# Expert rows of V summed on TensorE through a diagonal of weights, and dealt to two engines by stage

## The chip, the cores and the metric

The kernel runs on one core of one Trainium2 chip. The metric is the device time of one execution in microseconds (us). In the profile's words PE is TensorE, DVE is VectorE, ACT is ScalarE, POOL is GpSimd and SP is SyncE, which issues the loads of weights.

## What is computed

Two blocks of a small transformer on 256 tokens of width 1024, all in float32. The second block has two layers and two streams, the context (`ctx`) and the sequence (`x`). What matters here is its feed-forward part, a product-key mixture of experts: each token picks 128 experts (8 heads of 16), reads one row of `u` and one row of `v` for each, and sums:

```python
def peer_ffn(x, w_q, sub_keys, u_emb, v_emb):
    ...
    def chunk(xc):
        q = (xc @ w_q).reshape(PEER_CHUNK, PEER_HEADS, 2, PEER_HALF)
        s = jnp.einsum('thid,hikd->thik', q, sub_keys).astype(jnp.float32)
        s1, i1 = lax.top_k(s[:, :, 0], PEER_TOPK)
        s2, i2 = lax.top_k(s[:, :, 1], PEER_TOPK)
        ...
        top_s, pos = lax.top_k(cand, PEER_TOPK)
        eidx = jnp.take_along_axis(cidx, pos, axis=-1)
        gate = jax.nn.softmax(top_s, axis=-1)
        u = u_emb[eidx]
        hid = jax.nn.gelu(jnp.einsum('td,thkd->thk', xc, u))
        wgt = (gate * hid.astype(jnp.float32)).astype(xc.dtype)
        return jnp.einsum('thk,thkd->td', wgt, v_emb[eidx])
```

It is used three times: on `ctx` and on `x` in layer 0, and on `x` in layer 1. Layer 1's mixer on `x` reads the result of layer 0 on `x`, and the keys and values of layer 1 on `ctx` read that of layer 0 on `ctx`.

## The kernel before

**Runs and tiles.** The three uses are run 0 (`ctx`, layer 0), run 1 (`x`, layer 0) and run 2 (`x`, layer 1). A run has two tiles t of 128 tokens, one token to a partition. In each tile one "row" is one gather: POOL issues an indirect DMA that brings, for each of the 128 tokens, its k-th expert's row of 1024 floats (128 x 4 KB, 512 KB in all) into one of the eight slots of `ring`. A tile needs 128 U rows, 128 V rows and one "gate" row (a row of the modulation), so a run has 514 rows and the kernel 1542.

**Who uses a row.** DVE uses every one, in `expert_rows`. A U row is multiplied by the token's vector `xn_peer` and summed along it, which gives one column of `hid` (L1325, with a read of the accumulator). A V row is multiplied by its weight and added to `acc` (L1331; the first of a tile at L1328). The gate row multiplies `acc` (L1335), and the product is added to the stream at L1338. After the last U row of a tile, `gelu_first` and `gelu_last` turn `hid` into the weights `wgt`, with an exponential on ACT between them; no V row of the tile can be used ahead of that. POOL issues the rows in one order, tile after tile: 128 U, 128 V, gate. Before it issues into a slot it waits until the row that had the slot is used (`slot_used`).

**Where DVE takes the rows.** All other DVE work goes through `D_`, which runs the operation and then, by a number for each stage (`PACE`), a row for so many operations; `beside` puts in more where DVE would wait for a matmul. `chosen` and `weighted` keep it from rows whose expert numbers or weights are not there yet.

**The order of the stages.** Mixer 0 (layer 0 on `ctx`), the choice of experts for run 0, the first block (attention "ab", then attention "c"), mixer 1 (layer 0 on `x`), choice for run 1, mixer 3 (only the keys and values of layer 1 on `ctx`), mixer 2 (layer 1 on `x`), choice for run 2. A choice is `mixed_norm` (reads the mixer's last product), then for each of two tiles four calls of `choose`, one for a group of two heads: 45 DVE operations, the last of which writes 32 expert numbers to `eidx` (L1840). All eight choices of a run come one after the other; the weights of the tile's rows (`gelu_first`) come after all of them. Run 0's rows go on beside the first block and mixer 1. Mixer 3 is in run 1's first tile of V rows, and mixer 2 can't start until run 1's last row is added, since it normalises that sum.

**TensorE in those stretches.** It computes the products of a stage with 128x512 matmuls that each have a weight load of their own (L420). In an attention it goes through units of (head or group of heads, tile): scores (L537 in "ab", L632 in "c", L671 in a mixer), transposes of the probabilities (L554, L679), values; the eight PSUM banks are four for the scores of two units and four that rotate. While rows run alone it has nothing to do.

## Time and profile before

| | us |
|---|---|
| median of 3 runs | 3917.76 |
| lowest and highest of them | 3910.81, 3925.49 |
| the profiled execution | 3921.26 |
| its span in the trace | 3919.5 |

| engine | busy us | share of the span |
|---|---|---|
| DVE | 2800.7 | 71% |
| PE | 1918.4 | 49% |
| POOL | 1865.8 | 48% |
| ACT | 402.3 | 10% |

The span is the traced part of the profiled execution; the profiled execution has 1.8 us around it. A share of busy time is an average over stages that are held up by different things, so what counts is the stretch: which engine or transfer ends last there. DMA shares are the mean busy share of the core's 16 DMA engines, and the granted clock of TensorE has two levels in this profile, 1.00 (2.4 GHz) and 0.50 (1.2 GHz); numbers between are means over a window.

### The profile page before, as it was taken

To read this page: it belongs to the slowest core of one execution; us is meant where nothing else is said; L and a number is where in the kernel's file an instruction comes from. 1 tells how busy PE (TensorE), PEld (TensorE's weight loads), DVE (VectorE), ACT (ScalarE), POOL (GpSimd) and SP (SyncE) were. 2 spreads that over 40 slices of the span, in tenths; PEclk is the share of its full clock that TensorE was granted. 3 is DMA by queue.
4 is the path that set the end of the run, shared out by engine and by line. 5 is a ranking of instruction groups with operands and counts; after the bars stand their busy time and mean duration, and the time that the engine had idled before them with its cause. 6 is when DMAs were issued, how large, how long until landed. Compare 5 with 4: busy or idle time off the path is not lost.

```text
span 3919.5 us, 27161 instructions
## 1 busy us (share of the span) xinstructions
PE 1918.4 (49%) x8842; PEld 1226.2 (31%) x8842; DVE 2800.7 (71%) x4787; ACT 402.3 (10%) x917; POOL 1865.8 (48%) x1556
## 2 busy tenths in 40 slices
PE   6899995386885698790014000029899800000000
PEld 3558484354532346470002000014475700000000
DVE  2322279945869977769997988975411699998898
ACT  1310110023211210010000000002300100000000
POOL 0000023423636766627746777740000377577776
PEclk8999997588786699995557555559999955555555
DMA  6744489967889899979859999963144588699999
GB/s 206 247 172 161 172 285 385 351 233 259 291 313 345 305 352 388 399 249 322 281 172 381 371 355 363 373 243 139 66 149 166 204 290 283 236 378 359 380 374 345
DMA packets 402329, 1111.67 MB, mean 284 GB/s; under 512 B 37139, under 2 KB 91603, under 8 KB 401420
## 3 DMA queue, kind: packets, MB, share of 16 engines
q0 software_dynamic: 223024, 811.71, 56.4%
q1 hardware_dynamic: 179164, 298.22, 21.7%
q8 instruction: 71, 1.16, 0.1%
q14 instruction: 70, 0.57, 0.0%
HBM read 1105.52 MB, written 4.29 MB: 283 GB/s over the span
## 4 chain that ended last, share of the span: by engine, by line
DVE 39%; PE 34%; POOL 12%; issue 8%; DMA 5%; ACT 2%; DVEq 0%; SPq 0%; ACTq 0%; POOLq 0%
PE PS L420 31%; DVE acc L1331 12%; DVE ring L1325 12%; POOL ring L974 12%; DMA wring<-in_w_in 2%; DVE work L1778 1%; DVE work L1775 1%; DVE work L1776 1%; DVE work L1385 1%; DMA ring<-in_peer_u,eidx 1%; ACT work L1001 1%; DVE work L1388 1%; DMA ring<-in_peer_v,eidx 1%; DVE work L1834 1%; DVE work L1837 1%
## 5 line engine op out<-in xcount | busy, mean ns | idle before, releaser
L974 POOL DMA_INDIRECT ring<-in_peer_u,eidx x768 | 955.4, 1244 | 1290.1 <-DVE eidx L1840 516.1
L974 POOL DMA_INDIRECT ring<-in_peer_v,eidx x768 | 900.4, 1172 | 605.0 <-DVE acc L1331 214.1
L1331 DVE SCALAR_TENSOR_TENSOR acc<-ring,small,acc 128x1024 f32<-128x1024 f32 x762 | 977.4, 1283 | 89.6 <-DMA ring<-in_peer_v,eidx 26.5
L1325 DVE SCALAR_TENSOR_TENSOR ring<-ring,xn_peer 128x1024 f32<-128x1024 f32 x768 | 932.5, 1217 | 86.2 <-DMA ring<-in_peer_u,eidx 79.3
L420 PE MATMUL PS<-wring,xnT 128*128 128x512 f32 (+2 forms) x1728 | 743.5, 592 | 22.6 <-issue 17.8
L420 PE MATMUL PS<-xnT,wring 128*128 128x128 f32 (+1 forms) x2896 | 481.9, 329 | 23.6 <-DMA wring<-in_w_in 12.9
L428 PE MATMUL PS<-const,work 128*128 128x128 f32 (+1 forms) x358 | 58.6, 329 | 870.8 <-DVE work L1388 850.8
L420 PEld LDWEIGHTS PS<-wring,xnT 128*128 128x128 f32 x1728 | 332.6, 196 | 426.1 <-issue 418.4
L420 PEld LDWEIGHTS PS<-xnT,wring 128*128 128x128 f32 x2896 | 438.6, 194 | 66.0 <-DMA wring<-in_w_in 14.8
L428 PEld LDWEIGHTS PS<-const,work 128*128 128x128 f32 (+1 forms) x358 | 50.8, 167 | 880.9 <-DVE work L1388 855.1
L1001 ACT ACTIVATE work<-PS 128x512 f32<-128x512 f32 (+5 forms) x377 | 189.0, 525 | 1096.0 <-PE PS L420 774.5
L420 PE MATMUL PS<-wring,work 128*128 128x512 f32 (+2 forms) x640 | 260.3, 567 | 30.4 <-DMA wring<-in_w_out 20.6
L1385 DVE TENSOR_TENSOR work<-work 128x512 f32<-128x512 f32 (+1 forms) x112 | 88.0, 786 | 248.1 <-ACT work L1075 124.6
L420 PEld LDWEIGHTS PS<-wring,work 128*128 128x128 f32 x640 | 123.1, 194 | 163.3 <-issue 144.4
L1385 DVE TENSOR_TENSOR work<-PS,work 128x512 f32<-128x512 f32 x32 | 22.1, 689 | 173.7 <-PE PS L420 147.3
L420 PE MATMUL PS<-work 128*128 128x128 f32 (+1 forms) x512 | 99.9, 358 | 73.2 <-ACT work L1001 73.2
L1385 DVE TENSOR_TENSOR work<-PS,rows 128x512 f32<-128x512 f32 x24 | 16.6, 692 | 160.3 <-PE PS L420 160.2
L491 PE MATMUL PS<-wring,cT 128*32 128x128 f32 x1536 | 69.9, 357 | 99.0 <-issue 99.0
L420 PEld LDWEIGHTS PS<-work 128*128 128x128 f32 x512 | 87.9, 259 | 89.8 <-ACT work L1001 89.8
L1687 DVE TENSOR_REDUCE small<-PS 128x2 f32<-128x1024 f32 (+1 forms) x48 | 50.2, 1045 | 69.9 <-PE PS L671 69.4
L491 PEld LDWEIGHTS PS<-wring,cT 128*32 128x32 f32 x1536 | 61.5, 146 | 109.3 <-issue 109.2
L1013 ACT ACTIVATE small<-small 128x128 f32<-128x128 f32 x6 | 1.9, 311 | 704.5 <-DVE small L1397 704.4
(163 smaller groups left out, 1499.8 us busy)
## 6 DMA issues: line engine op xcount, KB each, us to landing
wring<-in_w_in SPq DMA_DIRECT2D x128, 1024.0 KB, 6.1
wring<-in_w_mod SPq DMA_DIRECT2D x48, 1024.0 KB, 12.4
wring<-in_peer_wq SPq DMA_DIRECT2D x24, 1024.0 KB, 5.2
wring<-in_ab_w_in SPq DMA_DIRECT2D x13, 1024.0 KB, 22.2
wring<-in_conv_out_w SPq DMA_DIRECT2D x12, 1024.0 KB, 5.0
wring<-in_w_out SPq DMA_DIRECT2D x12, 1024.0 KB, 11.2
ring<-in_peer_u,eidx POOLq DMA_INDIRECT x768, 6.2
ring<-in_peer_v,eidx POOLq DMA_INDIRECT x768, 6.1
```

What stands on the lines that cost most here:

```text
L420: ins = pe.matmul(o, a, b, start=(i == 0), stop=(i == n - 1))
L428: ins = pe.transpose(PS[0:width, b, j * P:(j + 1) * P], src[:, (g + j) * width:(g + j + 1) * width], ident)
L491: pe.matmul(strips[j], cT[:, kk, :], w(kk, j * P, (j + 1) * P), start=(kk == 0), stop=False)
L974: pool.indirect_dma_start(ring[:, m % NG, :], None, table, bass.IndirectOffsetOnAxis(ap=eidx[:, r % 2, t, k:k + 1], axis=0))\
L1001: A(act.activation(dst, src, ACT.Copy), *tag)
L1325: v.scalar_tensor_tensor(out=slot, in0=slot, scalar=1.0, in1=xn_peer[:, t, :], op0=ALU.mult, op1=ALU.mult, accum_out=hid[:, k:k + 1]).then ...
L1331: v.scalar_tensor_tensor(out=acc[:, :], in0=slot, scalar=wgt[:, k - NSEL:k - NSEL + 1], in1=acc[:, :], op0=ALU.mult, op1=ALU.add).then_inc ...
L1385: D_(v.tensor_tensor(o, a, b, ALU.mult), *tag)
L1388: D_(v.tensor_tensor(o, a, b, ALU.add), *tag)
L1687: D_(v.tensor_reduce(nmax[:, u % 2, 0:2], PS[:, b:b + 2, 0:nk], AX_X, ALU.max, negate=True))
L1775: D_(v.max_index(idx[:, 0:8], vals[:, 0:8], src))
L1776: D_(v.match_replace(scratch, vals[:, 0:8], src, -3e38))
```

## The change

**Who sums the V rows.** In five of the six tiles (all but the second tile of run 0) the V rows go to TensorE. For row k, ACT writes a 128x128 matrix that has the weights of row k on its diagonal (`diags`: the identity times the column `wgt[:, t, k]`, into one of `ND` = 5 buffers), and TensorE multiplies the row by it in two matmuls of 128x512 that accumulate in two PSUM banks over the 128 rows (`sum_rows`). DVE then reads the sum from PSUM when it multiplies by the gate row. A slot with such a row is free when its second matmul is done (`slot_summed`).

**In which order.** A list `ITEMS` now fixes the order in which POOL issues the rows, and from it which are TensorE's and which are DVE's. In run 0 V rows of the first tile stand beside the units of the attentions "ab" and "c" (5 a unit) and of mixer 1 (3 a unit), with the second tile's U rows between them. In runs 1 and 2 a first tile's U rows come first, then 48 of its V rows, then its V rows and the second tile's U rows in turn, then the rest of those U rows, the gate, the second tile's V rows.

**The other steps.** `hid` and `wgt` get a column block for each tile. The first tile of runs 1 and 2 gets its weights right after its own choice (in run 1 after mixer 3, which is now between the two choices), and the second tile is chosen after that, without rows beside it. `PACE` in the choices is 0.35 instead of 0.3 and 0.5. Run 0's weights are computed ahead of "ab" and ahead of mixer 1's attention. While rows are summed in "ab", "c" and mixer 1's attention two PSUM banks rotate instead of four.

```diff
-PACE = {"front0": 0.3, "ab": 0.8, "c": 0.8, "m1": 0.7, "front1": 0.5, "m3": 0.8, "front2": 0.5}
-
-PER_PRODUCT = {"ab": 6, "c": 6, "m1": 5, "m3": 4}
-
-BESIDE_QUERIES = 8
+PACE = {"front0": 0.35, "ab": 0.8, "c": 0.8, "m1": 0.7, "m3": 0.8, "front1": 0.35, "front2": 0.35}
+
+PER_PRODUCT = {"ab": 6, "c": 6, "m1": 5, "m3": 16}
+
+SUMS_PER_UNIT = {"ab": 5, "c": 5, 1: 3}
 
 
 GROUPS = 4
 
 COPIES = 32
 
-TURN_AT = {"c": (0, 0), "pooled 1": (0, 1)}
+TURN_AT = {"ab": (0, 0), "heads 1": (0, 1)}
...
+        ND = 5
+        diag = sb("diag", [P, ND, P])
...
+        ITEMS = []
+
+        def items(r, kind, t, first=0, last=NSEL):
+            ITEMS.extend((r, kind, t, k) for k in range(first, last))
+
+        def both(r, t, first):
+            for k in range(first, NSEL):
+                items(r, "v", 0, k, k + 1)
+                items(r, "u", 1, k - first, k - first + 1)
+            items(r, "u", 1, NSEL - first)
+
+        a, b = len(range(8)) * SUMS_PER_UNIT["ab"], 16 * SUMS_PER_UNIT["ab"]
+        U1_EARLY = 50
+        items(0, "u", 0)
+        items(0, "v", 0, 0, a)
+        items(0, "u", 1, 0, U1_EARLY)
+        items(0, "v", 0, a, b)
+        items(0, "u", 1, U1_EARLY)
+        items(0, "v", 0, b)
+        items(0, "gate", 0, 0, 1)
+        items(0, "v", 1)
+        items(0, "gate", 1, 0, 1)
+        for r in (1, 2):
+            items(r, "u", 0)
+            items(r, "v", 0, 0, 48)
+            both(r, 1, 48)
+            items(r, "gate", 0, 0, 1)
+            items(r, "v", 1)
+            items(r, "gate", 1, 0, 1)
+
+        def summed(r, kind, t, k):
+
+            return kind == "v" and not (r == 0 and t == 1)
+
+        PE_ITEMS = [m for m, it in enumerate(ITEMS) if summed(*it)]
+        DVE_ITEMS = [m for m, it in enumerate(ITEMS) if not summed(*it)]
+        ORDER = {m: (summed(*ITEMS[m]), n) for own in (PE_ITEMS, DVE_ITEMS) for n, m in enumerate(own)}
+        PLACE = {it: ORDER[m][1] for m, it in enumerate(ITEMS)}
+
+        def used_wait(m):
+            by_pe, n = ORDER[m]
+            return slot_summed if by_pe else slot_used, n + 1
+
+        def sums(r, t):
+            b = 6 if t == 0 else 4
+            return b, PS[:, b:b + 2, :].rearrange("p b n -> p (b n)")
...
+                    if u < len(units):
+                        sum_rows(SUMS_PER_UNIT.get(s, 0))
+                state["banks"] = list(range(6)) if s in ("ab", "c") else list(range(8))
+
+            def sum_rows(n):
+
+                for _ in range(n):
+                    m = PE_ITEMS[state["summed"]]
+                    r, _, t, k = ITEMS[m]
+                    b, _ = sums(r, t)
+                    if k == 0:
+                        take([b, b + 1], ("acc", r, t))
+                    pe.wait_ge(*at("diag", r, t, k))
+                    pe.wait_ge(g_landed[m % NG], 16 * (m // NG + 1))
+                    for c in range(2):
+                        ins = pe.matmul(PS[:, b + c, :], diag[:, state["summed"] % ND, :], ring[:, m % NG, 512 * c:512 * c + 512],
+                                        start=(k == 0), stop=(k == NSEL - 1))
+                    ins.then_inc(slot_summed, 1)
+                    state["summed"] += 1
...
+            for t in range(T):
+                sum_rows(NSEL)
             mixer(2)
             peer_front(2)
-            assert state["w"] == len(W)
+            for t in range(T):
+                sum_rows(NSEL)
+            assert state["w"] == len(W) and state["summed"] == len(PE_ITEMS)
...
+            for m, (r, kind, t, k) in enumerate(ITEMS):
+                if m >= NG:
+                    pool.wait_ge(*used_wait(m - NG))
...
+            def diags(n):
+
+                for _ in range(n):
+                    j = weighted["next"]
+                    r, _, t, k = ITEMS[PE_ITEMS[j]]
+                    if k == 0:
+                        act.wait_ge(*at("weights_of", r, t))
+                    if j >= ND:
+                        act.wait_ge(slot_summed, j - ND + 1)
+                    A(act.activation(diag[:, j % ND, :], ident, ACT.Copy, scale=wgt[:, t, k:k + 1]), "diag", r, t, k)
+                    weighted["next"] += 1
...
+                        if summed(r, "v", t, 0):
+                            v.wait_ge(slot_summed, PLACE[r, "v", t, NSEL - 1] + 1)
+                            v.tensor_tensor(acc[:, :], sums(r, t)[1], slot, ALU.mult).then_inc(slot_used, 1)
+                        else:
+                            v.tensor_tensor(acc[:, :], acc[:, :], slot, ALU.mult).then_inc(slot_used, 1)
...
+            def rows_upto(r, kind, t, k):
+
+                rows_at["upto"] = PLACE[r, kind, t, k] + 1
+                expert_rows(rows_at["upto"] - rows_at["next"])
+                assert rows_at["next"] == rows_at["upto"], (r, kind, t, k, rows_at)
+
+            def rows_free(r, kind, t, k):
+
+                rows_at["upto"] = PLACE[r, kind, t, k] + 1
...
+                if r == 1:
+                    rows_upto(0, "gate", 0, 0)
+                    rows_free(0, "gate", 1, 0)
...
-                        beside(0.5)
...
+            def choose_tile(r, t, beside_first=None):
+                for g in range(GROUPS):
+                    choose(r, t, g)
+                    if t == 0 and g == 0 and beside_first:
+                        beside_first()
+                top_shift(r, t)
+
+            def weigh(r, t):
+
+                gelu_first(r, t)
+                top_scale(r, t)
+                gelu_last(r, t)
...
-            peer_front(0, [], norm_ab)
+            mixed_norm(0, [])
+            rows_free(0, "u", 0, NSEL - 1)
+            for t in range(T):
+                choose_tile(0, t, norm_ab)
+            for t in range(T):
+                top_scale(0, t)
             first_block()
             pace("m1")
             mixer(1, [("product", "oT", "c", T - 1, 1)])
             pace("front1")
-            peer_front(1, [("product", "xnT", ("p", 0), T - 1, 1)])
-
-            expert_rows(2 * NI * T)
+            mixed_norm(1, [("product", "xnT", ("p", 0), T - 1, 1)])
+            rows_upto(0, "gate", 1, 0)
+            rows_free(1, "u", 0, NSEL - 1)
+            choose_tile(1, 0)
+            top_scale(1, 0)
+            pace("m3")
+            mixer(3, [("product", "xnT", ("m", 1), T - 1, 1)])
+            pace(None)
             gelu_first(1, 0)
             gelu_last(1, 0)
-            pace("m3")
-            mixer(3, [("product", "xnT", ("m", 1), T - 1, 1)])
-            expert_rows(NI * T)
-            gelu_first(1, 1)
-            gelu_last(1, 1)
-            expert_rows(NI * T)
-            pace(None)
+            choose_tile(1, 1)
+            weigh(1, 1)
+            rows_upto(1, "gate", 1, 0)
             mixer(2, [("product", "xnT", ("m", 3), T - 1, 1)])
             pace("front2")
-            peer_front(2, [("product", "xnT", ("p", 1), T - 1, 1)])
-            for t in range(T):
-                expert_rows(NI * T)
-                gelu_first(2, t)
-                gelu_last(2, t)
-            expert_rows(NI * T)
+            mixed_norm(2, [("product", "xnT", ("p", 1), T - 1, 1)])
+            rows_free(2, "u", 0, NSEL - 1)
+            choose_tile(2, 0)
+            weigh(2, 0)
+            pace(None)
+            choose_tile(2, 1)
+            weigh(2, 1)
+            rows_upto(2, "gate", 1, 0)```

**Run 2 on DVE, from the end of the choice to the end of the program.** L1325 is a U row, L1328 and L1331 are V rows, L1335 and L1338 the gate; the operations on `small` between them are the weights. Before:

```order
2590 L1397 TENSOR_SCALAR small<-small 128x128
2591 L1395 TENSOR_SCALAR small<-small 128x128
2592 L1378 RECIPROCAL small<-small 128x128
2593 L1385 TENSOR_TENSOR small<-small 128x128 x2
2594 L1328 TENSOR_SCALAR acc<-ring,small 128x1024
2595 L1331 SCALAR_TENSOR_TENSOR acc<-ring,small,acc 128x1024 x127
2596 L1335 TENSOR_TENSOR acc<-acc,ring 128x1024
2597 L1338 TENSOR_TENSOR h_x<-h_x,acc 128x1024
2598 L1325 SCALAR_TENSOR_TENSOR ring,small<-ring,xn_peer 128x1024 x128
```

After, from the first tile's last choice (L1949 writes the expert numbers, L1411 is a U row) to the start of the second tile's choice (L1883):

```order
2102 L1949 CAST eidx<-work 128x32
2103 L1955 COPY small<-small 128x8
2104 L1956 TENSOR_TENSOR small<-small 128x128
2105 L1411 SCALAR_TENSOR_TENSOR ring,small<-ring,xn_peer 128x1024 x81
...
2114 L1479 RECIPROCAL small<-small 128x128
2115 L1486 TENSOR_TENSOR small<-small 128x128
2116 L1481 TENSOR_TENSOR small<-small 128x128
2117 L1883 MAX work<-work 128x8
```

and the end of the program, from the second tile's last choice on:

```order
2296 L1949 CAST eidx<-work 128x32
2297 L1955 COPY small<-small 128x8
2298 L1956 TENSOR_TENSOR small<-small 128x128
2299 L1411 SCALAR_TENSOR_TENSOR ring,small<-ring,xn_peer 128x1024 x128
...
2311 L1423 TENSOR_TENSOR acc<-PS,ring 128x1024
2312 L1428 TENSOR_TENSOR h_x<-h_x,acc 128x1024
2313 L1423 TENSOR_TENSOR acc<-PS,ring 128x1024
2314 L1428 TENSOR_TENSOR h_x<-h_x,acc 128x1024
```

No V row is left on DVE here; the first tile's weights stand between the two choices instead of behind both, and 81 U rows are ahead of them in one piece.

**Mixer 1's attention on TensorE.** L671 and L733 are scores, L679 and L741 transposes, L420 and L464 values. Before:

```order
198 L671 MATMUL PS<-work 128x512 x6
199 L679 MATMUL PS<-const,work 128x128 x4
200 L420 MATMUL PS<-work 128x128 x4
201 L671 MATMUL PS<-work 128x512 x2
202 L679 MATMUL PS<-const,work 128x128 x4
203 L420 MATMUL PS<-work 128x128 x4
```

After (L532 is `sum_rows`, two matmuls to a row):

```order
214 L733 MATMUL PS<-work 128x512 x2
215 L532 MATMUL PS<-ring,diag 128x512 x6
216 L733 MATMUL PS<-work 128x512 x2
217 L532 MATMUL PS<-ring,diag 128x512 x6
218 L733 MATMUL PS<-work 128x512 x2
219 L741 MATMUL PS<-const,work 128x128 x4
220 L464 MATMUL PS<-work 128x128 x4
221 L532 MATMUL PS<-ring,diag 128x512 x6
```

Three rows now stand between one unit's values and the next unit's scores, and TensorE takes them in that order. In "ab" and "c" it is ten matmuls, five rows, to a unit.

## Rows read from the trace of the kernel before

**Rows 1.** The page's 40 slices of 98 us: tenths busy, granted clock, DMA share.
```profile
DVE  2322279945869977769997988975411699998898
...
PEclk8999997588786699995557555559999955555555
DMA  6744489967889899979859999963144588699999
```

**Rows 2.** Groups by line in two row-only stretches, 3551:3732 and 3734:3913: busy, mean ns, idle before.
```profile
L1325 DVE SCALAR_TENSOR_TENSOR ring<-ring,xn_peer 128x1024 f32<-128x1024 f32 x128 | 156.3, 1225 | 22.5 <-DMA ring<-in_peer_u,eidx 18.7
L974 POOL DMA_INDIRECT ring<-in_peer_u,eidx x122 | 136.2, 1116 | 37.2 <-issue 37.2
...
L1331 DVE SCALAR_TENSOR_TENSOR acc<-ring,small,acc 128x1024 f32<-128x1024 f32 x127 | 163.1, 1284 | 14.0 <-DVE acc L1331 0.9
```

**Rows 3.** Windows: length, busy (x) of PE, PEld, DVE, ACT, POOL; clock, DMA share, GB/s.
```profile
767.00:830.00 63.00, 35.20 (x180) 29.24 (x180) 53.62 (x106) 22.49 (x81) 38.86 (x31) 0.61 1.01 349
973.00:1028.00 55.00, 38.03 (x176) 33.29 (x174) 49.95 (x62) 20.95 (x75) 33.06 (x27) 0.66 0.80 266
1028.00:1244.00 216.00, 165.88 (x410) 78.30 (x408) 170.11 (x184) 28.10 (x49) 111.11 (x92) 0.84 0.90 334
830.00:973.00 143.00, 110.58 (x374) 66.06 (x374) 55.65 (x86) 38.35 (x79) 34.14 (x26) 0.87 0.54 196
2026.00:2104.00 78.00, 62.98 (x160) 29.98 (x160) 60.51 (x72) 16.84 (x30) 35.74 (x29) 0.86 0.72 263
3370.00:3915.00 545.00, 0.00 (x0) 0.00 (x0) 494.12 (x527) 0.31 (x1) 416.44 (x378) 0.50 0.97 364
```

**Rows 4.** The same windows view: an attention and a mixer's rest with rows and without.
```profile
1244.00:1361.00 117.00, 67.60 (x227) 39.27 (x228) 114.19 (x223) 34.17 (x92) 91.34 (x70) 0.60 0.89 308
2722.60:2780.00 57.40, 43.52 (x230) 25.42 (x227) 45.91 (x93) 33.81 (x92) 0.00 (x0) 0.93 0.00 1
1361.00:1709.00 348.00, 296.54 (x934) 178.97 (x933) 248.59 (x300) 30.72 (x51) 205.02 (x156) 0.91 0.95 355
2780.00:3062.00 282.00, 274.19 (x931) 168.59 (x931) 59.84 (x92) 27.73 (x48) 0.00 (x0) 1.00 0.43 147
```

**Rows 5.** DVE in order of time: ends of choices, starts of two choices, run 1's end.
```profile
662.08 0.18 DVE L1840 CAST eidx<-work 128x32 int32<-128x32 f32 x1
695.49 0.17 DVE L1840 CAST eidx<-work 128x32 int32<-128x32 f32 x1
...
1722.63 0.29 DVE L1774 MAX8 work<-work 128x8 f32<-128x128 f32 x1 [2.61 <-ACT work L1001]
...
2614.54 1.23 DVE L1338 TENSOR_TENSOR h_x<-h_x,acc 128x1024 f32<-128x1024 f32 x1
...
3076.07 0.29 DVE L1774 MAX8 work<-work 128x8 f32<-128x128 f32 x1 [13.72 <-ACT work L1001]
...
3226.07 0.18 DVE L1840 CAST eidx<-work 128x32 int32<-128x32 f32 x1
3268.59 0.18 DVE L1840 CAST eidx<-work 128x32 int32<-128x32 f32 x1
...
3345.47 0.18 DVE L1840 CAST eidx<-work 128x32 int32<-128x32 f32 x1
3364.68 0.18 DVE L1840 CAST eidx<-work 128x32 int32<-128x32 f32 x1
```

**Rows 6.** Windows of 4 us of 128x512 matmuls, around a wait for weights.
```profile
1616.00:1620.00 4.00, 0.00 (x0) 0.00 (x0) 2.62 (x3) 0.00 (x0) 3.39 (x3) 0.77 1.04 402
1620.00:1624.00 4.00, 3.80 (x5) 1.75 (x6) 2.48 (x3) 0.00 (x0) 3.39 (x3) 0.50 1.02 398
1624.00:1628.00 4.00, 4.00 (x9) 1.74 (x9) 3.17 (x4) 0.00 (x0) 3.39 (x3) 0.87 1.03 401
```

**Rows 7.** Groups by line and shape: 128x512 matmuls in 2800:2900, and ACT's 128x128 copies.
```profile
L420 PE MATMUL PS<-wring,xnT 128*128 128x512 f32 x157 | 67.7, 592 | 0.0
...
L1001 ACT ACTIVATE work<-PS 128x128 f32<-128x128 f32 x60 | 16.5, 276 | 142.2 <-PE PS L494 131.6 <-PE PS L420 10.4
```

More of the change, by code:

```diff
@@ L378, in _ @@
         def _(pe):
-            state = {"rot": 0, "w": 0, "user": {}, "banks": 8}
+            state = {"rot": 0, "w": 0, "user": {}, "banks": list(range(8)), "summed": 0}
             def take(banks, key):
@@ L388, in rot @@
             def rot(key):
-                b = 8 - state["banks"] + state["rot"] % state["banks"]
+                b = state["banks"][state["rot"] % len(state["banks"])]
                 state["rot"] += 1
@@ L460, in attention @@
             def attention(s, units, scores, turns, values, between=None):
-                state["banks"] = 4
+                state["banks"] = [4, 5] if s in SUMS_PER_UNIT else [4, 5, 6, 7]
                 for u in range(len(units) + 2):
@@ L1201, in mixer @@
                     return
+                turn(f"heads {r}")
                 for u in range(len(M_UNITS) + 2):
+                    if u < len(M_UNITS):
+                        diags(SUMS_PER_UNIT.get(r, 0))
                     if r == 0 and u and u % 2 == 0:
@@ L1281, in peer_front, with top_exp @@
                 scores_in(T - 1, GROUPS - 1)
-            def top_exps(r):
-                for t in range(T):
-                    act.wait_ge(*at("top_shift", r, t))
-                    A(act.activation(pick[:, t, :], pick[:, t, :], ACT.Exp), "top_exp", r, t)
+            def top_exp(r, t):
+                act.wait_ge(*at("top_shift", r, t))
+                A(act.activation(pick[:, t, :], pick[:, t, :], ACT.Exp), "top_exp", r, t)
             modulation(0, 0)
@@ L1682, in mixer @@
                     return
+                turn_to_v(f"heads {r}")
                 for u in range(len(M_UNITS) + 1):
```

142 lines of the change are left out of this document (71 added, 71 removed).

## Prediction

> **What bounds the kernel now.** I read the slices first [rows 1]: counting from 1, DVE is at nine tenths in slices 7 and 8 (choice for run 0) and 13 and 14 (mixer 1's attention), and mostly at eight or nine in 19 to 26 (choice and rows of run 1) and 33 to 40 (those of run 2), where DMA is full too but for the choices. Then the groups by line in stretches with rows alone [rows 2]. A V row keeps DVE for 1.284 us and the 127 of them leave it idle for only 14 us: there DVE sets the pace, 1.39 us a row. A U row needs 1.225 us and 0.08 for its accumulator, and DVE waits 18.7 us for landings: there the transfers set the pace. Both come to nearly the same. The window over run 2's end [rows 3] says it in one number: 386 rows in 545 us, 1.41 us each, DMA at 0.97 and 364 GB/s, while DVE is busy 494. So **a V row off DVE saves almost nothing where rows run alone**: DMA is a few per cent behind it. The room is where rows do not flow at the DMA's pace because DVE is choosing. A group of two heads takes 19.2 us without rows (3345.47 to 3364.68), 33.4 with 14 rows (662.08 to 695.49) and 42.5 with 23 (3226.07 to 3268.59) [rows 5], that is 19.2 + 1.01 a row; the row counts are those of the order of instructions. In the choice of run 2 only 128 rows pass in 290 us, since the first tile's V rows have no weights until all eight groups are chosen.
>
> **Milestones.** Run 1's choice starts at 1722.6 and its last row is added at 2615.8; run 2's choice starts at 3076.1, and the span ends at 3919.5 [rows 5]. Between them lies mixer 2, 460 us without rows, which the change leaves alone. That gives three stretches: up to 1722.6, 893 us, 843 us.
>
> **Run 2 after, in order.** The first group 19.2, three groups with 16 rows each 3 x 35.4, so 125 us and 47 rows. Then 81 U rows in one piece, 81 x 1.41 = 114. The weights: eleven small operations at the choice's mean (19.2 / 45 = 0.43), 5 us, and 3 to start the sums, 8. The second choice without rows, 4 x 19.2 + 2 = 79; beside it 48 V rows at 1.41 take 68, so they are hidden and the eight slots are full at its end. Left are 80 V and 128 U rows, less 8 in the slots: 200 x 1.41 = 282. Weights again 8, then 120 V rows, 169, and 6 for the last sum, gate and store. Sum **791 against 843, 52 saved**. The old order by the same prices: 19.2 + 5 x 42 + 35.4 + 19.2 + 6 + 545 + 6 = 841, so the prices hold.
>
> **Run 1 after.** 125 and 4 for the gates' softmax. Then mixer 3 with 81 rows: before it took 78 us with 15 rows, of which DVE was idle 17 [rows 3]; 66 more rows at 1.31 are 86, less 10 of that idle time and 6 for the weights that are now counted apart, 148. Then 8, 79, 282, 8, 169 and 3 as in run 2, and 10 for four 1 MB loads for mixer 2 that share the DMA at 402 GB/s [rows 6]. Sum **836 against 893, 57 saved**, 12 of it because no V rows of run 0 stand in the first group now.
>
> **Up to run 1's choice.** Here things move both ways. Choice 0 carries 16 rows more, 16 us; then 17 U rows in a piece, 24, and the weights, 6, now stand ahead of "ab": +46. Attention "ab" took 63 us and "c" 55 for eight units [rows 3]. A unit's five V rows need 7.05 us of transfers; TensorE works 4.4 us on a unit of "ab" at a mean clock of 0.61, and five rows cost it 10 x 0.43 = 4.3 us at the full clock [rows 7]. They stand in its queue ahead of the next unit's scores, so transfers and the handing over (ACT's diagonal 0.28 [rows 7], its copy of the probabilities, the values, about 2 us) add up: 9 us a unit, 72 each, +9 and +17. The bounds are 7 us (transfers alone) and 15 (both at the low clock). The stretch 830 to 973 has DVE idle for 87 us and hides 50 U rows; without the weights it loses 5. The stretch 1028 to 1244 has some 18 rows fewer and the weights more, -6. Mixer 1's attention took 117 us with 4 to 5 U rows a unit on DVE, and mixer 2's, the same without rows, 57.4, which is 3.55 a unit [rows 4]; with three rows TensorE has 43.5 / 16 = 2.7 us and 6 x 0.43 = 2.6, so 6.0 a unit with the handing over, 96 in all, -21 (bounds 57 and 178). Mixer 1's rest took 348 us with 150 rows, mixer 2's 282 [rows 4]: 0.44 a row, 20 rows fewer and no weights in it, -15. Sum **+25**. The two banks fewer, the 640 diagonals on ACT (0.28 each, ACT is idle nine tenths of the time) and the reads of the sums from PSUM I take as hidden behind the rows; if the copies were on the path at a unit's end each unit would lose 1 us, 32 in all.
>
> **Sum.** 25 - 57 - 52 = -84. The profiled execution took 3921.3, so it would take 3837; that execution is 3.5 above the median, so the forecast is **3834**.
>
> **TensorE's clock** is the term I trust least. At 0.50 five 128x512 matmuls fill 3.8 us [rows 6], 0.76 us each, and twice the full clock's pace is 0.86: a V row then takes 1.52 to 1.72 us, more than its transfer. At 1.00 it is 0.86, so TensorE would be busy 61% of a V-only stretch, in steps of 1.4 us. In the trace it fell after a gap of more than 4 us between matmuls and was back within some 4 us of solid work [rows 6]. I take the full clock: when TensorE falls behind at the low one it has no gaps at all, which is the state in which the clock came back. The Trainium skill, "TensorE: Matmul & The Clock Gate", Part 1 ("HAM oscillation — how this bites in real kernels"), says that a matmul loop that waits for each transfer can lose the full clock again and again; that speaks against this change and is the third rival. No row here shows 0.5 us gaps alone.
>
> **Rivals.**
> Rows get faster. With weights in flight beside them the DMA engines moved 402 GB/s [rows 6], at which a row is 1.30 us, against 364 with rows alone. If that gap comes from DVE's load beside POOL's issue (1.12 us busy and 0.30 between two [rows 2]), then fewer rows on DVE close it: 800 rows in the two runs' ends at 0.11 less, -88, **3746**. Against it: in the U stretch DMA is full and DVE waits for it. The Trainium skill, "GPSIMD Engine Reference", Key points, has GpSimd share its SBUF interfaces with DVE operations of two SBUF inputs, which a row's operation is; by it the gain would be largest where V rows run with DVE idle.
> The clock stays low in V-only stretches. 240 rows at 0.11 to 0.31 more, 26 to 74 us; nearer the upper end, which is the doubled pace of 157 matmuls, some 60: **3894**. It decides only if TensorE's short gaps count as idle.
> Slower: TensorE becomes the bound in the attentions too. At the low clock a unit of "ab" and "c" is 15 us and one of mixer 1 is 11: 6 x 16 + 5 x 16 = 176, with the 60 above 236, **4070** in full. The program gets slower than before once 84 of it is there. For it: the clock was 0.61, 0.66 and 0.60 in these attentions [rows 3, 4]; against it: mixer 2's ran at 0.93, and more matmuls a unit leave fewer gaps.
> The change doesn't do what it says: the 48 V rows do not pass beside the second choice, because the ring is used in order and one slot waits on DVE. Twice 68 us come back, **3970**. The written order has 48 V rows ahead of the first such U row, which speaks against it.
>
> **How the numbers follow.** Forecast 0.62, faster rows 0.16, low clock in V stretches 0.13, TensorE bound in the attentions 0.06, no overlap 0.03. A measurement of this kernel can tell 0.5%, 20 us, from no change. Below 3898 lie the forecast but for 0.02, the faster rows and half of the low-clock case: 0.83 faster; 0.08 the same; 0.09 slower. The range goes from the faster rows to just over the low-clock case, 3750 to 3905; what is left out is the last two rivals and a little at the low end.
>
> **What would show it.** Right: windows of run 2's V-only end at 1.38 to 1.42 us a row with DMA near 0.98 and TensorE busy 60 to 70% at a clock near 1; some 55 V rows passing in the second choice while DVE does 19 us groups; run 1 from first choice to last add near 836, run 2 near 791; attention units of 9, 9 and 6 us. Wrong: V rows at 1.5 or more at clock 0.50 (third case), a POOL pitch of 1.3 with DVE idle (second), or a first run-1 choice later than 1780, which would mean that the attentions cost more than I gave them.

## Result: the kernel got slower

The changed kernel takes **3993 us** (median of 4 runs, 3987 to 4002), the kernel before beside it 3916 (3911 to 3925): the ratio is **1.020, 95% interval 1.017 to 1.022**. The forecast was 3834 with a range to 3905, so both the number and the sign are wrong. The profiled execution took 3996, its span is 3994.4.

The page's 40 slices, now of 100 us, answer to [rows 1]: TensorE's busy tenths, VectorE's, TensorE's granted clock, the DMA share.

```profile
PE   6899984288898788797248773999899900977399
...
DVE  2322289925347548736978446004611598844600
...
PEclk8999997599998899899569996999999955999699
DMA  6754499987778759957798999873144579899987
```

VectorE is idle in the last two slices, as the change meant it to be. TensorE has its nines there instead, with the clock at nine tenths or more, and DMA has 8 and 7 where it had 9. The groups by line (line, engine, operation, count, busy, mean ns, idle before and its releaser) say what it is busy with. They answer to [rows 2, 7].

```profile
L532 PE MATMUL PS<-ring,diag 128*128 128x512 f32 x2560 | 1157.5, 604 | 520.3 <-ACT diag L1084 421.7
L1044 POOL DMA_INDIRECT ring<-in_peer_v,eidx x768 | 793.7, 1033 | 622.6 <-PE PS L532 499.6
...
L1084 ACT ACTIVATE diag<-const,small 128x128 f32<-128x128 f32 x640 | 251.6, 401 | 876.5 <-PE PS L532 864.6
```

**This is the number that the prediction had wrong.** 640 rows are summed by TensorE, with two matmuls each in the code, 1280. The trace has 2560 of this form: a float32 matmul of the program appears as two instructions, 0.43 us each in a full row of them. A row therefore costs four times 0.43, not two. GpSimd waited 500 us for slots that TensorE had not yet freed, and ScalarE 865 us for a free diagonal. TensorE's own 421.7 us before diagonals are no lateness of ScalarE: 416 of them lie in five waits at the start of a stretch of rows, before which the tile has no weights, and the other ten waits come to 5.4 us.

Windows of the changed kernel, by stage, with the columns of [rows 3, 4] (start and end, length, busy of PE, PEld, DVE, ACT and POOL with counts, clock, DMA share, GB/s): attention "ab", "c", mixer 1's attention, mixer 1's rest, run 1's second choice, the stretch in which V and U rows alternate, U rows alone behind it, run 1's V-only stretch, run 2's U rows in a piece, run 2's V-only stretch.

```profile
811.00:908.00 97.00, 91.47 (x328) 46.97 (x328) 20.54 (x41) 35.15 (x116) 37.29 (x41) 0.98 0.83 284
1040.00:1139.00 99.00, 93.50 (x329) 51.86 (x327) 19.90 (x34) 34.88 (x110) 37.35 (x40) 0.99 0.66 221
1340.00:1480.00 140.00, 127.39 (x444) 61.41 (x444) 48.04 (x99) 49.93 (x141) 45.12 (x48) 0.99 0.56 180
1480.00:1815.00 335.00, 290.10 (x940) 176.84 (x941) 220.12 (x221) 26.15 (x45) 163.35 (x122) 0.96 0.85 317
2109.00:2184.00 75.00, 75.00 (x174) 33.27 (x173) 69.08 (x242) 17.23 (x43) 40.40 (x43) 0.99 0.84 295
2184.50:2400.00 215.50, 163.12 (x338) 57.57 (x336) 99.49 (x164) 32.33 (x81) 160.95 (x164) 1.00 1.01 394
2400.00:2460.00 60.00, 0.00 (x0) 0.00 (x0) 57.91 (x94) 0.00 (x0) 45.98 (x48) 0.54 1.03 408
2470.00:2685.00 215.00, 215.00 (x503) 95.18 (x502) 0.00 (x0) 49.01 (x123) 112.86 (x121) 1.00 0.85 297
3278.00:3398.00 120.00, 0.00 (x0) 0.00 (x0) 98.83 (x162) 0.31 (x1) 96.00 (x78) 0.50 0.93 333
3770.00:3985.00 215.00, 215.00 (x502) 95.19 (x501) 0.00 (x0) 48.94 (x122) 112.01 (x120) 1.00 0.83 296
```

In the two V-only stretches TensorE is busy for 215.00 of 215 us: 503 instructions / 4 = 126 rows, 1.71 us each, at the full clock. Rows alone went at 364 GB/s with DMA at 0.97 before [rows 3]; now it is 297 at 0.85. In the first stretch TensorE is busy for 91 to 94% of the attentions that carry sums. The waits of the V-only stretch (who waited for what: us in total, times, longest) name the same engine:

```profile
ACT diag L1084 <- PE PS L532: 163.3, 123, 2.8
...
POOL ring L1044 <- PE PS L532: 93.5, 118, 2.3
```

VectorE in order of time, answering to [rows 5]: the starts of run 1's and run 2's choice, run 1's last addition, four ends of a group of two heads in run 2's choice, run 2's last addition.

```profile
1825.40 0.29 DVE L1883 MAX8 work<-work 128x8 f32<-128x128 f32 x1 [13.72 <-ACT work L1059]
...
2689.04 1.22 DVE L1428 TENSOR_TENSOR h_x<-h_x,acc 128x1024 f32<-128x1024 f32 x1
...
3148.96 0.29 DVE L1883 MAX8 work<-work 128x8 f32<-128x128 f32 x1 [13.71 <-ACT work L1059]
...
3167.95 0.18 DVE L1949 CAST eidx<-work 128x32 int32<-128x32 f32 x1
...
3206.71 0.18 DVE L1949 CAST eidx<-work 128x32 int32<-128x32 f32 x1
3242.14 0.18 DVE L1949 CAST eidx<-work 128x32 int32<-128x32 f32 x1
3277.59 0.18 DVE L1949 CAST eidx<-work 128x32 int32<-128x32 f32 x1
...
3988.76 1.23 DVE L1428 TENSOR_TENSOR h_x<-h_x,acc 128x1024 f32<-128x1024 f32 x1
```

| stretch | before | forecast | after |
|---|---|---|---|
| up to run 1's choice | 1722.6 | 1747.6 | 1825.4 |
| run 1, choice to last addition | 893 | 836 | 865 |
| run 2, choice to the span's end | 843 | 791 | 845 |

So the first stretch is 103 us longer than before, and the two runs together give back only some 26.

### The profile page after: what moved, and what is told of

The parts are those of the page before. It is cut to its first block, busy times and chain, and to the rows that moved or that the text cites. A ratio compares the mean times of both kernels' runs of the same rounds, so it can differ in the third digit from the quotient of the medians.

```text
span 3994.4 us, 32297 instructions
## 1 busy us (share of the span) xinstructions
PE 3004.0 (75%) x11402; PEld 1658.3 (42%) x11402; DVE 2031.7 (51%) x4147; ACT 645.1 (16%) x1553; POOL 1661.2 (42%) x1556
## 2 busy tenths in 40 slices
PE   6899984288898788797248773999899900977399
DVE  2322289925347548736978446004611598844600
DMA  6754499987778759957798999873144579899987
## 4 chain that ended last, share of the span: by engine, by line
PE 56%; DMA 13%; DVE 12%; POOL 10%; issue 6%; ACT 2%; SPq 0%; DVEq 0%; ACTq 0%; POOLq 0%
PE PS L464 29%; PE PS L532 23%; POOL ring L1044 10%; DMA ring<-in_peer_v,eidx 5%; DVE ring L1411 4%; DMA ring<-in_peer_u,eidx 3%; DMA wring<-in_w_mod 2%; DMA wring<-in_w_in 2%; ACT work L1059 1%; DVE work L1486 1%; PE PS L553 1%; PE PS L733 1%; DVE work L1884 1%; DVE work L1887 1%; DVE work L1885 1%
## 5 line engine op out<-in xcount | busy, mean ns | idle before, releaser
L532 PE MATMUL PS<-ring,diag 128*128 128x512 f32 x2560 | 1157.5, 604 | 520.3 <-ACT diag L1084 421.7
L1044 POOL DMA_INDIRECT ring<-in_peer_u,eidx x768 | 857.5, 1117 | 1544.4 <-DVE work L1884 492.4
L1411 DVE SCALAR_TENSOR_TENSOR ring<-ring,xn_peer 128x1024 f32<-128x1024 f32 x768 | 932.2, 1221 | 332.5 <-DMA ring<-in_peer_u,eidx 324.8
L1044 POOL DMA_INDIRECT ring<-in_peer_v,eidx x768 | 793.7, 1033 | 622.6 <-PE PS L532 499.6
L532 PEld LDWEIGHTS PS<-ring,diag 128*128 128x128 f32 x2560 | 477.4, 192 | 1178.2 <-ACT diag L1084 614.8
L464 PE MATMUL PS<-wring,xnT 128*128 128x512 f32 (+2 forms) x1728 | 736.8, 588 | 22.1 <-issue 14.2
L464 PE MATMUL PS<-xnT,wring 128*128 128x128 f32 (+1 forms) x2896 | 485.7, 330 | 43.9 <-DMA wring<-in_w_in 28.7
L464 PEld LDWEIGHTS PS<-wring,xnT 128*128 128x128 f32 x1728 | 329.5, 194 | 421.5 <-issue 413.7
L464 PEld LDWEIGHTS PS<-xnT,wring 128*128 128x128 f32 x2896 | 440.1, 195 | 88.8 <-DMA wring<-in_w_in 32.4
L1084 ACT ACTIVATE diag<-const,small 128x128 f32<-128x128 f32 x640 | 251.6, 401 | 876.5 <-PE PS L532 864.6
L1059 ACT ACTIVATE work<-PS 128x512 f32<-128x512 f32 (+5 forms) x377 | 187.9, 529 | 1113.1 <-PE PS L464 757.1
L464 PE MATMUL PS<-wring,work 128*128 128x512 f32 (+2 forms) x640 | 260.0, 567 | 15.6 <-DMA wring<-in_w_out 5.3
L1423 DVE TENSOR_TENSOR acc<-PS,ring 128x1024 f32<-128x1024 f32 x5 | 6.1, 1225 | 448.6 <-PE PS L532 440.5
L1486 DVE TENSOR_TENSOR work<-work 128x512 f32<-128x512 f32 (+1 forms) x112 | 88.2, 787 | 252.6 <-ACT work L1149 145.0
L472 PE MATMUL PS<-const,work 128*128 128x128 f32 (+1 forms) x358 | 57.4, 324 | 188.7 <-DVE work L1489 155.1
L464 PEld LDWEIGHTS PS<-wring,work 128*128 128x128 f32 x640 | 123.0, 194 | 148.1 <-issue 127.8
L1417 DVE SCALAR_TENSOR_TENSOR acc<-ring,small,acc 128x1024 f32<-128x1024 f32 x127 | 162.8, 1282 | 25.6 <-DMA ring<-in_peer_v,eidx 20.3
L464 PE MATMUL PS<-work 128*128 128x128 f32 (+1 forms) x512 | 72.4, 285 | 46.8 <-ACT work L1059 46.8
```

The lines of the kernel that those rows point to most:

```text
L464: ins = pe.matmul(o, a, b, start=(i == 0), stop=(i == n - 1))
L472: ins = pe.transpose(PS[0:width, b, j * P:(j + 1) * P], src[:, (g + j) * width:(g + j + 1) * width], ident)
L532: ins = pe.matmul(PS[:, b + c, :], diag[:, state["summed"] % ND, :], ring[:, m % NG, 512 * c:512 * c + 512], start=(k == 0), stop=(k == NS ...
L1044: pool.indirect_dma_start(ring[:, m % NG, :], None, tables[kind], bass.IndirectOffsetOnAxis(ap=eidx[:, r % 2, t, k:k + 1], axis=0))\
L1059: A(act.activation(dst, src, ACT.Copy), *tag)
L1084: A(act.activation(diag[:, j % ND, :], ident, ACT.Copy, scale=wgt[:, t, k:k + 1]), "diag", r, t, k)
```

## Experiments

The theory (theory A in the expectations): the price of a row on TensorE is the whole cause, it acts in two places that are far apart in time (the attentions of the first stretch, the V-only tiles), and the rest of the forecast stands. Rivals: the changed order of the rows, the 640 diagonals on ScalarE, the release of ring slots.

### Half the price, nothing else changed

```diff
-                    for c in range(2):
+                    for c in range(2 if k in (0, NSEL - 1) else 1):
                         ins = pe.matmul(PS[:, b + c, :], diag...
```

> Left out of the computation: of every V row that TensorE sums, except a tile's first and last, the second 512 columns, so each row costs TensorE half as much; ring, diagonals, gathers and order stay as in the changed kernel (3993 us). Theory A, TensorE's price of a row (1.71 us at full clock, the engine 100% busy in the V-only stretches) is what the time goes to: a row then costs 0.86 us, the two V-only tiles fall to the pace of the transfers, 1.28 to 1.41 us a row (-40 to -55 us each), the attention units with five rows fall from 12.6 to about 9 us (-25 us each of the two attentions), those with three from 8.7 to about 7 (-30): about 3820 us, 3790 to 3850. Theory B, the changed order of the rows, ScalarE's 640 diagonals or the releases of ring slots set the pace, and TensorE is only busy beside them: less than 20 us gained, 3975 to 3995.

Measured: **3775 us** (2 runs, 3772 to 3779), 0.964 of the kernel before (0.958 to 0.970): 218 us less than the changed kernel, for 630 matmuls of the program left out (the trace has 1300 instructions of `sum_rows` for 2560). The windows are "ab", "c", mixer 1's attention and the two V-only stretches:

```profile
807.00:872.00 65.00, 55.77 (x238) 29.99 (x239) 21.05 (x42) 32.78 (x111) 34.85 (x38) 0.96 1.02 361
1012.00:1072.00 60.00, 54.60 (x239) 34.80 (x238) 19.21 (x34) 32.73 (x109) 33.82 (x36) 1.00 0.91 335
1277.00:1377.00 100.00, 86.87 (x350) 43.30 (x349) 47.97 (x99) 48.96 (x142) 44.74 (x48) 0.99 0.75 252
2375.00:2500.00 125.00, 105.93 (x195) 28.85 (x194) 0.00 (x0) 38.93 (x97) 92.89 (x100) 1.00 1.03 409
3625.00:3750.00 125.00, 106.05 (x195) 28.78 (x194) 0.00 (x0) 38.89 (x97) 92.39 (x100) 1.00 1.03 410
```

With the same order, diagonals and slots, the attentions fall from 97, 99 and 140 us to about 70, 63 and 100 (the first two windows end 6 and 2 us before the last sum), and TensorE's 195 instructions in 125 us of a V-only stretch are 97.5 rows, 1.28 us each at 409 GB/s. Order, diagonals and slots are therefore not what the changed kernel lost its time to. The run also is a test of the rest of the prediction, since its rows cost what the prediction charged:

```profile
1723.74 0.29 DVE L1883 MAX8 work<-work 128x8 f32<-128x128 f32 x1 [13.72 <-ACT work L1059]
...
2526.99 1.22 DVE L1428 TENSOR_TENSOR h_x<-h_x,acc 128x1024 f32<-128x1024 f32 x1
...
2986.79 0.30 DVE L1883 MAX8 work<-work 128x8 f32<-128x128 f32 x1 [13.71 <-ACT work L1059]
```

Run 2 takes 3776.7 - 2986.8 = 790 us, where the prediction had 791; run 1 takes 805 against 836, the first stretch 1724 against 1748. It came out below the expected 3790 to 3850 in two places: run 1's choice came 102 us earlier than in the changed kernel, where the three attentions had been given 80, and each V-only tile took 166 us for 223, 57 less where 40 to 55 had been expected.

### The V-only tiles back on VectorE

```diff
-            return kind == "v" and not (r == 0 and t == 1)
+            return kind == "v" and t == 0
...
-            for t in range(T):
-                sum_rows(NSEL)
+            sum_rows(NSEL)
...
```

> The second tile's V rows of the second and third run go back to VectorE; all else as in the changed kernel. Theory A (a V row alone costs 1.71 us on TensorE against 1.39 on VectorE): 2 x 128 x 0.32 = 82 us less, about 3912 us, 3895 to 3930. Theory B (the loss is in the first stretch and in the order of the rows, the V-only tiles are as fast as the transfers allow): 3980 to 3995, no change.

Measured: **3905 us** (10 runs, 3888 to 3932), 0.998 of the kernel before (0.995 to 1.001): 88 us less than the changed kernel, as theory A had it. From the last addition of run 2's first tile to that of its second:

```profile
3718.72 1.23 DVE L1426 TENSOR_TENSOR h_x<-h_x,acc 128x1024 f32<-128x1024 f32 x1
...
3898.51 1.23 DVE L1426 TENSOR_TENSOR h_x<-h_x,acc 128x1024 f32<-128x1024 f32 x1
```

These are 180 us; in the changed kernel it was 223 (3765.73 to 3988.76). Twice 43 is 86.

### Run 0 back on VectorE

```diff
-SUMS_PER_UNIT = {"ab": 5, "c": 5, 1: 3}
-TURN_AT = {"ab": (0, 0), "heads 1": (0, 1)}
+SUMS_PER_UNIT = {}
+TURN_AT = {"c": (0, 0), "pooled 1": (0, 1)}
...
-        items(0, "u", 0)
-        items(0, "v", 0, 0, a)
-        items(0, "u", 1, 0, U1_EARLY)
...
+        for t in range(T):
+            items(0, "u", t)
+            items(0, "v", t)
+            items(0, "gate", t, 0, 1)
...
-            return kind == "v" and not (r == 0 and t == 1)
+            return kind == "v" and r > 0
...
```

> The first run's rows all go back to VectorE in the order and with the pace numbers of the kernel before (its TensorE is then free of sums in both first attentions and in the mixer's attention); second and third run as in the changed kernel. Theory A (the sums' 1.71 us a row make the attention units 12.6 instead of about 7 to 8 us long, and that is the 103 us by which the second run's choice came later): 3993 - 103 = about 3890 us, 3875 to 3910. Theory B (the lateness came from the earlier turns of the norm and the other order, which would be given back later): 3940 to 3995.

Measured: **3902 us** (10 runs, 3882 to 3923), 0.997 of before (0.994 to 1.000), 92 us less than the changed kernel. Run 1's choice starts 85 us earlier, at 1740.26, not the whole 103:

```profile
1739.00 1.22 DVE L1421 TENSOR_TENSOR h_c<-h_c,acc 128x1024 f32<-128x1024 f32 x1
1740.26 0.29 DVE L1871 MAX8 work<-work 128x8 f32<-128x128 f32 x1
```

The second row begins as the first ends: here run 0's last row stands before run 1's first choice, in the kernel before the choice began 18 us ahead of it. That placing would account for the 18 us; it was not tried apart. The other 7 us of the 92 come behind it: run 2's first tile took 606 us in place of 617.

### Both edits at once

> Both edits at once: TensorE sums only the first tile's V rows of the second and third run, those that partly go beside the second choice. Theory A (the two losses are apart in time and add up): 3993 - 103 - 82 = about 3810 us, 3795 to 3830, which is faster than the kernel before (3917) by the overlap beside the second choice. Theory B (the overlap is worth nothing, because the transfers are what both tiles share): 3900 to 3925, the same as before.

Measured: **3813 us** (4 runs, 3799 to 3821), **0.974 of the kernel before (0.968 to 0.979)**. The two losses add up: 3993 - 88 - 92 = 3813. TensorE now sums only the first tile's V rows of runs 1 and 2. The windows are run 1's second choice, the alternating stretch and run 2's V-only stretch on VectorE:

```profile
2001.00:2076.00 75.00, 66.83 (x153) 29.68 (x154) 68.72 (x242) 16.73 (x43) 41.27 (x43) 0.93 0.86 308
2180.00:2330.00 150.00, 92.56 (x190) 31.84 (x188) 86.57 (x141) 17.48 (x44) 114.32 (x118) 0.92 1.03 410
...
3640.00:3790.00 150.00, 0.00 (x0) 0.00 (x0) 138.36 (x109) 0.00 (x0) 117.05 (x107) 0.50 0.98 374
```

So the idea of the change pays where VectorE is taken by something else: 42 V rows are fetched beside the 75 us of the second tile's choice, and with every second row on TensorE the rows pass at 410 GB/s, 1.28 us each, although a row costs TensorE 1.71. The V-only stretch stays at VectorE's 1.39. No run has the new order with every row on VectorE, so how much of the 100 us against the kernel before is the order's alone is not shown.

### The V-only tiles dealt to both engines

The diff is against the fourth experiment.

```diff
-            return kind == "v" and t == 0 and r > 0
+            return kind == "v" and r > 0 and (t == 0 or k % 2 == 1)
...
+                            v.tensor_tensor(acc[:, :], acc[:, :], sums(r, t)[1], ALU.add).then_inc(*step("dve", "both_sums", r))
...
```

> As the fourth experiment (3812 us), but the second tile's V rows of the second and third run are dealt: odd rows summed by TensorE, even ones by VectorE, the two sums added at the end (one more addition of 1.2 us a tile). Theory A (a V-only tile goes at the pace of its slower engine: 1.39 us a row on VectorE alone, 1.71 on TensorE alone, 0.86 for each pair member when dealt, so the gathers' own 1.25 us that the first experiment showed is what is left): 2 x 128 x (1.39 - 1.27) = 31 us less, about 3782 us, 3770 to 3795. Theory B (with any large VectorE operations beside it a gather takes 1.38 us): no gain, 3805 to 3820.

Measured: **3803 us** (4 runs, 3793 to 3805), 0.970 of before (0.968 to 0.973), the fastest kernel of this study that computes everything. It is about 10 us below the fourth experiment, a third of what was expected. Run 2's V-only stretch goes as theory A had it:

```profile
3640.00:3790.00 150.00, 113.43 (x230) 39.32 (x229) 74.53 (x58) 22.09 (x55) 112.03 (x115) 0.99 1.02 405
```

115 rows in 150 us are 1.30 us each, TensorE is busy 76% and VectorE 50%. From gate to gate it takes 169 us against 180 in the fourth experiment (3628.56 to 3797.15, and 3619.81 to 3800.30). In run 1 the same stretch gained only 5 us: its first 80 rows or so were issued at 1.33 to 1.64 us, 364 GB/s over 2380:2480. The rest was lost to a first tile that took 2 to 4 us longer in each run. Theory B ("no gain") is refuted by run 2's stretch alone; the medians of the two kernels are from different chips and 10 us apart, which is no more than the runs of one kernel scatter.

### What held the rows at 1.39 to 1.41 us before

In the first experiment the gathers ran faster than the 1.41 us a row at which the prediction had the transfers. So the kernel before was run with half of its products and weighted additions left out on VectorE.

```diff
-v.scalar_tensor_tensor(out=slot, in0=slot, scalar=1.0, in1=xn_peer[:, t, :], ...
+v.scalar_tensor_tensor(out=slot[:, 0:512], in0=slot[:, 0:512], scalar=1.0, in1=xn_peer[:, t, 0:512], ...
-v.scalar_tensor_tensor(out=acc[:, :], in0=slot, scalar=wgt[...], in1=acc[:, :], ...
+v.scalar_tensor_tensor(out=acc[:, 0:512], in0=slot[:, 0:512], scalar=wgt[...], in1=acc[:, 0:512], ...
```

> The kernel before, its products and its weighted additions on VectorE done over the first 512 of 1024 columns (the second half of both is left out of the computation); all gathers as before. It asks what sets the 1.39 to 1.41 us a row of the row-only stretches. Theory A (the transfers, as the prediction took it): the stretches keep 1.39 to 1.41 us a row, and the time falls only where VectorE interleaves rows with other work, 3870 to 3910 us. Theory B (VectorE's own pace of 1.28 + 0.11 us, or its hold on what GpSimd needs): row-only stretches at 1.25 us a row, 128 x 6 x 0.13 = 100 us less for the V rows alone, 3700 to 3800 us.

Measured: **3655 us** in one run against 3913, 258 us less. Every byte was still fetched. A U and a V stretch of run 2:

```profile
3325.00:3465.00 140.00, 0.00 (x0) 0.00 (x0) 76.18 (x218) 0.00 (x0) 104.65 (x110) 0.50 1.03 409
3510.00:3640.00 130.00, 0.00 (x0) 0.00 (x0) 76.17 (x102) 0.00 (x0) 99.22 (x102) 0.50 1.03 409
```

Both run at 1.27 to 1.28 us a row and 409 GB/s. Theory A of this experiment, transfers as the limit at 1.40, is refuted; the gain is even larger than theory B's range. The two halves were then taken apart, each the upper or lower pair of lines of the same diff:

> The kernel before, only the U products on VectorE over the first 512 of 1024 columns (the second half of these products is left out of the computation); V additions whole. It parts the 258 us that both halved gave. Theory A (a U row in a row-only stretch at 1.41 us waits for transfers that VectorE's own work beside them slows; with short products they come at 1.28): U stretches 1.28 to 1.30 us a row, V stretches stay 1.39; with the choices' interleaved rows about half of the 258 us, 3770 to 3810. Theory B (U rows are bound by the transfers alone, all of the gain was in the V rows): 3890 to 3915.

Measured: **3719 us** in one run against 3911, 192 less. That is outside the expected 3770 to 3810: the choices, which interleave U products with other work of VectorE, gain most (run 2's takes 223 us for 289, its row-only U stretch some 17 us less than before). A U stretch and a V stretch:

```profile
3395.00:3505.00 110.00, 0.00 (x0) 0.00 (x0) 59.51 (x170) 0.00 (x0) 83.78 (x87) 0.50 1.03 410
3560.00:3620.00 60.00, 0.00 (x0) 0.00 (x0) 55.43 (x44) 0.00 (x0) 46.90 (x44) 0.50 0.99 377
```

The V stretch stays at 1.39 (VectorE's 55.43 us are 43.2 additions of 1.284).

> The kernel before, only the weighted V additions on VectorE over the first 512 of 1024 columns (the second half of the weighted sum is left out of the computation); U products whole. Theory A (VectorE's 1.28 + 0.11 us a row is what holds V stretches at 1.39, and U stretches keep their own 1.41): V stretches at 1.28, U stretches at 1.39 to 1.42; the rest of the 258 us, 3770 to 3830. Theory B (V rows too are held by the transfers, all of the gain was in the U rows): 3890 to 3915.

Measured: **3822 us** in one run against 3911, 89 less, just in range. A V stretch of run 1 and a U stretch of run 2:

```profile
2445.00:2540.00 95.00, 0.00 (x0) 0.00 (x0) 55.60 (x74) 0.00 (x0) 72.44 (x75) 0.50 1.03 409
3510.00:3625.00 115.00, 0.00 (x0) 0.00 (x0) 110.09 (x179) 0.00 (x0) 87.88 (x90) 0.50 1.02 406
```

The V stretch is at 1.27 to 1.28, as expected: with whole additions VectorE needs 1.284 and 0.11 between two, which is 1.39. (The two halves gave 192 and 89 us, more together than the 258 of both.) The U stretch is a miss of theory A. Its products are whole and yet 90 rows pass in 115 us, 1.28 each, where they took 1.41 before, with VectorE busy for 110 of them.

GpSimd's groups by line say more: run 2's last V stretch of the kernel before (3740:3905), two pieces of run 1's U stretch in the eighth experiment (2222:2267, 2270:2385), and run 2's V-only stretch of the first experiment (3625:3750).

```profile
L974 POOL DMA_INDIRECT ring<-in_peer_v,eidx x118 | 129.4, 1097 | 36.6 <-issue 35.7 <-DVE acc L1331 0.9
...
L974 POOL DMA_INDIRECT ring<-in_peer_u,eidx x30 | 38.4, 1279 | 10.2 <-issue 8.5 <-DVE acc L1335 0.9 <-DVE ring L1325 0.7
...
L974 POOL DMA_INDIRECT ring<-in_peer_u,eidx x90 | 88.2, 980 | 27.4 <-issue 27.4
...
L1044 POOL DMA_INDIRECT ring<-in_peer_v,eidx x100 | 94.0, 940 | 32.9 <-PE PS L532 16.8 <-issue 16.1
```

In the first three GpSimd waits for almost no slot, as far as the profile shows: a row takes its gather and the 0.30 us behind it, 1.10 + 0.30 in the V stretch, 1.28 + 0.30 at the start of the U stretch, 0.98 + 0.30 later in the same stretch. So the slow pace of a U stretch is GpSimd's own, with VectorE waiting for landings, and [rows 2] had it already: 1.116 and 37.2 us of "issue" in 122 rows. In a stretch of whole V additions GpSimd's sum and VectorE's chain come to the same 1.39 to 1.40, and these runs don't part the two. In the last row GpSimd did wait for slots, 16.8 us in 125, while TensorE waited 18.6 for landings, so there the transfers are what is left to set the 1.28.

What makes a gather long is open. What ran before the stretch does not settle it: behind short V additions the U stretch above began slowly and then found 1.28; the third experiment's 81 U rows behind a choice took 1.41 and 1.55 and then 1.28; and behind the alternating stretch the U rows kept 1.28 in the changed kernel (2400:2460 above, 408 GB/s) but went at 1.39 to 1.40 in run 2 of the first experiment. In the fifth experiment's run 1 the V rows too came slowly, with gathers of 1.11 us, although both VectorE and TensorE waited for landings.

## Why the prediction was wrong

**The step that failed** is the price of a row in "TensorE's clock" and in the attentions: "five rows cost it 10 x 0.43 = 4.3 us at the full clock [rows 7]", "at 1.00 it is 0.86, so TensorE would be busy 61% of a V-only stretch". The 0.43 us is right, 67.7 us for 157 in [rows 7] and 215 for 503 here. But it is the price of an instruction of the trace, and the 10 was a count of matmuls of the code. The page of the kernel before held the warning: it counts 8842 matmuls on TensorE where the program issues 4776, and its matmuls with `cT` (line 491) are 1536, for 768 in the code. A row costs **1.71 us at the full clock**. By the Trainium skill, "FP8 and Floating Point Precision", "TensorE Precision Notes", a true float32 matmul makes four passes through the array; two instructions a matmul are what the trace shows, and how the passes lie in them no run here shows.

With 1.71 in the prediction's own steps: 4.3 us more in each of 16 units of "ab" and "c", 69; 2.6 more in each of 16 of mixer 1's, 41; 0.30 more (over 1.41) in 2 x 120 V-only rows, 72. Together 182, and 3834 + 182 = 4016 against 3993 measured. The 23 us that remain are errors of both signs. Up to run 1's choice the mended sum has +135 and +103 was measured (the attentions "ab" and "c" took 97 and 99 us, not 106); run 1 has 872 for 865, and run 2 has 827 for 845. A V-only tile took 223 us from addition to addition, because the eight rows that already lay in the slots had to be summed too: 128 x 1.71 = 219, not 120 x 1.71 = 205.

**Point by point.**

- *Run 2, -52.* Measured +2. The group of a choice held to a tenth: 19.2 us without rows, 35.4 with 16. Up to the first tile's last addition (3765.73) it took 617 us against the sum's 616. The V-only tile and what follows it took 228 against 175. That is the whole miss. In the first experiment the run took 790.
- *Run 1, -57.* Measured -28, by the same tile. In the fourth experiment, with the V-only tile on VectorE, 818, that is -75: more than forecast, though 18 us of it are run 0's last rows, which stood behind the start of the choice before and stand ahead of it there.
- *Up to run 1's choice, +25.* Measured +103. What stands ahead of "ab" held (+44 against +46), and so did the stretches between the attentions (132 us for 138, 201 for 210, 335 for 333). The attentions did not: 97, 99 and 140 us against 72, 72 and 96. At the half price they took 70, 63 and 100. The bounds given for them, 7 to 15 us a unit of "ab", did hold the 12.1 and 12.4 measured, as a price of the low clock; the value taken between the bounds rested on the wrong count. (Mixer 2's 57.4 us are 3.59 a unit and not 3.55, which moves nothing.)
- *The diagonals.* 0.40 us each and not 0.28, but hidden, as assumed: 5.4 us of waits once a stretch of rows is under way.
- *TensorE's clock, "the term I trust least".* It was right. The granted clock is 1.00 in both V-only stretches, and 0.98 and 0.99 in the attentions, where it had been 0.61, 0.66 and 0.60 [rows 3, 4]. The second rival, low clock in V-only stretches, did not come about; the warning of the Trainium skill, "TensorE: Matmul & The Clock Gate", Part 1, on loops that wait for transfers, had nothing to bite on where TensorE never waits. In the first experiment TensorE did wait for landings, busy 85% of the V-only stretches, and the clock was 1.00, so no run here shows that loss.
- *Faster rows (rival).* Right in substance: 1.27 to 1.31 us a row, 394 to 410 GB/s, in V-only stretches dealt to both engines or at TensorE's half price and in the alternating ones. Its mechanism, VectorE's load beside GpSimd's issue, is borne out as far as GpSimd's gather plus 0.30 us is the pace. "In the U stretch DMA is full" was a misreading (the 1.41 is GpSimd's 1.116 and its 0.305 of "issue" in [rows 2]): a share of 0.97 to 0.99 at 364 GB/s is no limit, since 1.03 at 410 was reached. The gather itself took 0.93 us with VectorE idle (112.86 / 121 in the V-only stretch of the changed kernel) and 1.09 beside whole V additions (117.05 / 107). That goes the way of the Trainium skill, "GPSIMD Engine Reference", Key points, by which GpSimd shares its SBUF interfaces with VectorE and contends with operations of two SBUF inputs. But beside whole V additions VectorE's own chain has the same 1.39, and beside the same U products gathers took 0.98 and 1.28 us, so how much time this sharing costs is not shown.
- *Slower (rival): TensorE becomes the bound in the attentions too.* This is what happened, in the place that the rival named and by another cause: not the low clock but twice the price at the full one. It was priced at 4070 and given 0.06.
- *The change doesn't do what it says (rival).* Refuted: 42 V rows pass in the second choice.

The prediction named its own test, "a first run-1 choice later than 1780, which would mean that the attentions cost more than I gave them"; it came at 1825.

## What to carry to other kernels

Before a new operation is priced from a trace, count the trace's instructions of that form against those that the code issues: the ratio is part of the price. Hand work to a second engine where the first is held by something else; where a single engine has only the moved work to do, compare its price with the pace that it replaces (here 1.71 against 1.39), and if it is dearer, deal the work to both. Do not call a stretch bound by transfers from a DMA share near 1 alone, nor because the engine that uses them waits for landings. Look whether the engine that issues them waits for a slot: where it doesn't, its own time per transfer is the pace. Then halve the work of the engine beside it and see whether the rate moves.

## What the hardware showed that was not expected

- A float32 128x512 matmul of the program is two instructions of 0.43 us at the full clock, and 1024 columns through one 128x128 diagonal take 1.71 us (215.00 us for 503 instructions).
- Random rows of 4 KB for 128 partitions were gathered at up to 409 to 410 GB/s, 1.27 to 1.28 us per 128 rows, with the profile's DMA share at 1.03. At 364 GB/s that share already reads 0.97.
- Between two such gathers GpSimd is idle 0.30 us, and one keeps it for 0.94 us with VectorE idle, 0.98 in the fast stretches, 1.09 to 1.10 beside whole V additions and up to 1.28 in the slow pieces of U stretches. Where it waits for no slot, that sum is the pace of the rows.
- The same U stretch, with the same instructions, has two paces, 1.28 and about 1.4 to 1.6 us a row, and keeps either for dozens of rows. What switches it is open.
- With TensorE busy 76% in short pieces (2184.5:2400, 163 of 215.5 us) the granted clock stayed at 1.00.
